# Splitting a kernel's prologue into column chunks and feeding the first projection tile by tile

**Profile.** One profiled execution on the slowest core, in us unless ns is written; L12 is line 12 of the kernel. 1 busy time (PEld: TensorE's weight loads), 2 busy tenths in 40 slices (PEclk: granted clock), 3 DMA queues, 4 the chain that ended last, 5 costly groups with the idle time before them and its releaser, 6 DMA issues.

```text
span 646.9 us, 10920 instructions; the slowest of 8 cores (626.5 to 646.9 us)
## 1 busy us (share of the span) xinstructions
PE 573.2 (89%) x4610; PEld 454.1 (70%) x4610; DVE 414.7 (64%) x595; ACT 305.2 (47%) x476; POOL 52.7 (8%) x72
## 2 busy tenths in 40 slices
PE   6876899999996998996849999989981799999897
PEld 5534778888784786993438888867761688888665
DVE  4486827446854984959737677657681576674864
ACT  4416011266039148483226666446651465563753
POOL 0505520000000000004002000000030000000000
PEclk8788799999998999997959999989997699999999
DMA  8999669799699879999997988498289339885961
GB/s 233 337 318 342 211 205 300 279 287 340 228 292 340 277 277 316 335 349 295 221 257 251 288 276 264 160 313 293 67 267 296 118 87 289 267 272 155 328 235 41
DMA packets 53265, 166.71 MB, mean 258 GB/s; under 512 B 3508, under 2 KB 13108, under 8 KB 45984
## 3 DMA queue, kind: packets, MB, share of 16 engines
q1 hardware_dynamic: 48832, 155.85, 74.2%
q0 software_dynamic: 4240, 9.99, 6.6%
q10 hardware_dynamic: 144, 0.17, 0.1%
HBM read 165.28 MB, written 0.70 MB: 257 GB/s over the span
## 4 chain that ended last, share of the span: by engine, by line
PE 67%; DMA 20%; DVE 4%; ACT 3%; SPq 2%; issue 2%; POOL 1%; DVEq 0%
PE bank L500 14%; PE bank L501 13%; PE bank L502 13%; DMA ring<-in_l_w_in 9%; DMA spread<-mod_rows 9%; PE bank L560 6%; PE bank L678 6%; PE bank L485 4%; PE bank L572 3%; DMA ring<-in_l_ffn_w_out 3%; PE bank L544 3%; PE bank L515 2%; SPq L428 1%; SPq L437 1%; DVE h_lo L1158 1%
## 5 line engine op out<-in xcount | busy, mean ns | idle before, releaser
L1292 DVE TENSOR_TENSOR w_lo<-ring,w_hi 128x1024 fp32r<-128x1024 f32 (+1 forms) x140 | 158.2, 1161 | 65.8 <-ACT w_hi L885 65.5
L885 ACT ACTIVATE w_hi<-ring 128x1024 fp32r<-128x1024 f32 (+1 forms) x140 | 136.8, 1007 | 86.7 <-DMA ring<-in_l_ffn_w_in 33.5
L500 PE MATMUL bank<-w_hi,hT_hi 128*128 128x512 f32 (+1 forms) x192 | 75.4, 393 | 2.9 <-DVE hT_lo L1298 2.9
L502 PE MATMUL bank<-w_lo,hT_hi 128*128 128x512 f32 (+1 forms) x192 | 74.0, 386 | 0.0
L501 PE MATMUL bank<-w_hi,hT_lo 128*128 128x512 f32 (+1 forms) x192 | 73.9, 385 | 0.0
L560 PEld LDWEIGHTS bank<-u,ring 128*128 128x128 f32 x512 | 67.0, 193 | 7.7 <-issue 4.2
L560 PE MATMUL bank<-u,ring 128*128 128x146 f32 (+1 forms) x512 | 68.8, 296 | 2.4 <-DMA ring<-in_gate_w 2.1
L500 PE MATMUL bank<-h_hi,ring_split 128*128 128x350 f32 x168 | 61.2, 364 | 4.2 <-DVE h_lo L1158 3.4
L485 PE MATMUL bank<-ring,cond 128*32 128x512 f32 x384 | 47.3, 626 | 9.7 <-DVE rows L1062 5.6
L501 PE MATMUL bank<-h_hi,ring_split 128*128 128x350 f32 x168 | 55.5, 330 | 0.0
L502 PE MATMUL bank<-h_lo,ring_split 128*128 128x350 f32 x168 | 55.4, 330 | 0.0
(11 more groups left out here) (165 smaller groups left out, 821.0 us busy)
## 6 DMA issues: line engine op xcount, KB each, us to landing
ring<-in_l_mod_w SPq DMA_DIRECT2D x24, 2048.0 KB, 17.2
ring<-in_l_ffn_w_in SPq DMA_DIRECT2D x20, 2048.0 KB, 16.5
ring<-in_l_ffn_w_out SPq DMA_DIRECT2D x10, 2048.0 KB, 14.7
ring<-in_gate_w SPq DMA_DIRECT2D x8, 2048.0 KB, 14.6
spread<-mod_rows POOLq DMA_DIRECT2D x10, 512.0 KB, 18.4
h<-in_x_slots SPq DMA_DIRECT2D x8, 525.0 KB, 12.2
ring<-in_l_w_in SPq DMA_DIRECT2D x4, 1024.0 KB, 15.8
ring<-in_l_w_in SPq DMA_DIRECT2D x2, 2048.0 KB, 19.9
```

Of the source, the lines that this page charges most:

```text
L500: pe.matmul(out, x_hi, hi, start=first, stop=False)
L502: return pe.matmul(out, x_hi, lo, start=False, stop=final)
L885: act.activation(w_hi[:, i % NSPLIT, 0:n], src, ACT.Copy).then_inc(hi_ready, 1)
L1292: dve.tensor_tensor(w_lo[:, i % NSPLIT, 0:n], src, w_hi[:, i % NSPLIT, 0:n].bitcast(F32), ALU.subtract).then_inc(lo_ready, 1)
```

**Starting point.**

| what | value |
|---|---|
| time, median of 2 runs | 656.18 us (650.82 and 661.55) |
| the profiled execution's own time | 648.73 us |
| its span, slowest of 8 cores | 646.9 us (cores: 626.5 to 646.9) |
| PE busy | 573.2 us, 89% |
| DVE busy | 414.7 us, 64% |
| ACT busy | 305.2 us, 47% |
| POOL busy | 52.7 us, 8% |
| DMA | 166.71 MB, mean 258 GB/s |
| chain that ended last | PE 67%, DMA 20%, DVE 4%, ACT 3% |

**Computes.**

```python
def rms_norm(x, g):
    y = x32 * lax.rsqrt(jnp.mean(x32 * x32, axis=-1, keepdims=True) + EPS)
    return y * g
...
    m = jax.nn.silu(cond) @ mod_w + mod_b            # (1024) @ (1024 x 6144)
    sh1, sc1, g1, sh2, sc2, g2 = split(m, 6)
    h = rms_norm(x, mix_pre_g) * (1.0 + sc1) + sh1
    z = h @ w_in                                     # gate branch | recurrent branch
    gate_br, rec = jnp.split(z, 2, axis=-1)
    u = centred_depthwise_conv(rec, conv_w, conv_b)
    hf, sf = rglru_direction(u, wa[0], ba[0], wx[0], bx[0], lam[0], h0[:, 0], False)
    hb, sb = rglru_direction(u, wa[1], ba[1], wx[1], bx[1], lam[1], h0[:, 1], True)
    y = ((hf + hb) * gelu(gate_br)) @ w_out
    x = x + g1 * rms_norm(y, mix_post_g)
    h = rms_norm(x, ffn_pre_g) * (1.0 + sc2) + sh2
    x = x + g2 * rms_norm(swiglu(h, w_in, w_out), ffn_post_g)
```

**Modification.** The first modulation weight is laid out as four column chunks of 2 MB, each with all 1024 input rows and the 256 shift and 256 scale columns of two channel tiles. Recurrent block 0's weight (1 MB) is loaded ahead of them. Scale and shift of tiles 2q and 2q+1 are finished after chunk q, and PE multiplies a tile of `h` into both output halves of block 0 (six banks held) as soon as it is split, tile 0 first, between the chunks' modulations. The sum of squares is taken from single tiles, by token quarters in four groups of 32 output partitions; root and reciprocal act on 263 columns in place of 1050, and four small matmuls spread the result. POOL has no tensor work in the prologue: its pair sums are gone, and its splits are DVE's. Small DVE set-up operations go ahead of the statistics. The order of later modulation slots among recurrent blocks and gates, and of their rows on DVE, is changed, with none dropped or added. The same bytes of weights are read.

```diff
-    for what in ("rec 0", "mod", "mod", "rec 1", "mod", "mod", "rec 2", "mod", "rec 3", "mod", "gates 0", "mod", "gates 1", "mod",
-                 "rec 4", "mod", "rec 5", "mod", "mod", "gates 2", "mod", "gates 3", "mod",
-                 "rec 6", "mod", "mod", "rec 7", "gates 4", "mod", "gates 5", "mod", "mod", "mod", "gates 6", "gates 7",
-                 "branch 0", "mod"):
+    for what in ("rec 2", "mod", "rec 3", "mod", "mod", "mod", "gates 0", "gates 1", "mod", "mod",
+                 "rec 4", "mod", "rec 5", "mod", "gates 2", "mod", "gates 3", "mod", "mod",
+                 "rec 6", "mod", "rec 7", "gates 4", "mod", "mod", "gates 5", "mod", "mod", "gates 6", "mod", "gates 7", "mod",
+                 "branch 0", "mod", "mod"):
...
-    mixer = mod_items(0, 0)
+    mixer = [("rec", 0)] + [("cmod", q) for q in range(CHUNKS)]
...
+            def slot_stats(k):
+                ...
+                pe.wait_ge(squared, k + 1)
+                for j, (t0, t1) in enumerate(TOKENS):
+                    last = pe.matmul(out[32 * j:32 * (j + 1), 0:t1 - t0], ones[:, 0:32], squares[:, k % 4, t0:t1],
+                                     start=k == 0, stop=k == KT - 1)
...
+            def chunk_modulation(q):
+                out = claim(pe, ("cmod", q))
+                pe.wait_ge(cond_ready, 1)
+                w = weights(pe, ("cmod", q))
+                for k in range(KT):
+                    for j in range(4):
+                        last = pe.matmul(out[32 * j:32 * (j + 1), 0:P], cond[:, k:k + 1].to_broadcast([P, 32]),
+                                         w[:, k * SEG + j * P:k * SEG + (j + 1) * P], start=k == 0, stop=k == KT - 1)
+                last.then_inc(ready, 1)
+
+            def chunk_columns(q):
+                out = claim(pe, ("cols", q))
+                pe.wait_ge(chunk_rows_ready, q + 1)
+                pe.matmul(out[:, 0:4], rows[:, 0, q * P:(q + 1) * P], ident[:, 0:P:32], start=True, stop=True).then_inc(ready, 1)
...
-            slot_stats(KT // 2 - 2)
-            slot_stats(KT // 2 - 1)
-            modulation(0, 0, range(3))
-            ...
-            modulation(0, 0, [3])
-            first_columns()
-            warm_up(ident, PAUSE, bank[bank_of(("pos", 6, 2))])
+            for k in range(KT - 3, KT):
+                slot_stats(k)
+            ...
+            spread_rstd()
+            warm_up(ident, PAUSE, bank[bank_of(("pos", 6, 0))])
+
+            def first_channels(k):
+                for j in range(2):
+                    recurrent(0, j, [k])
+
+            chunk_modulation(0)
+            chunk_columns(0)
+            warm_up(ident, PAUSE, bank[bank_of(("pos", 6, 0))])
+            for q in range(1, CHUNKS):
+                chunk_modulation(q)
+                first_channels(2 * q - 2)
+                chunk_columns(q)
+                first_channels(2 * q - 1)
+            first_channels(KT - 2)
+            first_channels(KT - 1)
...
+            split_rec(0)
+            for j in range(4):
+                taken(dve, ("rstd", j))
+            norm_slots(0)
+            norm_slots(1)
+            for q in range(CHUNKS):
+                chunk_rows(q)
+                if q:
+                    norm_slots(2 * q + 1)
+                unit = ("cols", q)
+                src = take(dve, unit)
+                dve.tensor_copy(cols[:, :].rearrange("p (h k) -> p h k", h=2)[:, :, 2 * q:2 * q + 2], src[:, 0:4].rearrange("p (h k) -> p h k", h=2)
+                                ).then_inc(freed[bank_of(unit)], 1)
+                taken(dve, unit)
+                if q + 1 < CHUNKS:
+                    norm_slots(2 * q + 2)
+                for k in (2 * q, 2 * q + 1):
+                    if k < KS:
+
+                        dve.wait_ge(h_ready, k + 1)
+                        link(dve.tensor_scalar(h[:, k, :], h[:, k, :], cols[:, KT + k:KT + k + 1], cols[:, k:k + 1], ALU.mult, ALU.add))
+                        dve.tensor_tensor(h_lo[:, k, :], h[:, k, :], h_hi[:, k, :].bitcast(F32), ALU.subtract).then_inc(low_ready, 1)
```

More of the change, by code:

```diff
@@ L45 @@
 KS, KSW = 7, 7 * LB
[L46 to L49, removed]
+TOK = (NCOL + 3) // 4
+TOKENS = [(t, t + TOK) for t in (0, TOK, 2 * TOK, NCOL - TOK)]
+CHUNKS = 4
 PARTS = ((0, SEG, 0), (SEG, D, 0), (D, PK, 1))
@@ L59 @@
 C_ID, C_GRP, C_RECMASK, C_AM, C_OHF, C_OHB, C_ONE = 0, 128, 256, 286, 302, 318, 334
-NCONST = 337
+C_FIRST = 337
+NCONST = C_FIRST + 128
 V_C, V_GA, V_GX, V_LAM, V_STATE, V_CONVW, V_CONVB = 0, 8, 72, 136, 200, 216, 248
@@ L129, in ffn @@
         return out + [("hid", layer, NSTEP - 1, 0), ("hid", layer, NSTEP - 1, 1)]
-    return ([("pos", k, c) for k in range(KT) for c in range(CT)] + [("stat", c) for c in range(CT)] + [("mod", 0, 0), ("cols",)]
-            + mixer + y("wout") + halves(0) + ffn(0, "wout")
+    chunks = [("cmod", 0), ("cols", 0)] + [(kind, q) for q in range(1, CHUNKS) for kind in ("cmod", "cols")]
+    return ([("pos", k, c) for k in range(KT) for c in range(CT)] + [("stat",)] + [("rstd", j) for j in range(4)] + chunks
+            + [("rec", 0, j, c) for j in range(2) for c in range(CT)] + mixer
+            + y("wout") + halves(0) + ffn(0, "wout")
             + y("down0") + [("post", "down0"), ("pre", "pool")] + [("pooled", i) for i in range(3)]
@@ L144, in last_reads @@
 def last_reads():
-    steps = mod_items(0, 0) + MIXER + ITEMS[len(items_in_order()[0]):]
+    steps = [("cmod", q) for q in range(CHUNKS)] + [("rec", 0, 1)] + MIXER + ITEMS[len(items_in_order()[0]):]
     at = {x: i for i, x in enumerate(steps)}
@@ L168, in banks @@
 def banks():
-    held, out, turn = [0] * 8, {}, 0
+    held, out, turn = [0] * 8, {}, 3
     for u in UNITS:
-        if u[0] == "mod":
+        if u[0] in ("mod", "cmod", "stat"):
             b = 7
-        elif u[0] == "stat":
-            b = 4 + u[1]
+        elif u[0] == "rstd":
+            b = 3 + u[1]
+        elif u[0] == "cols":
+            b = 6
+        elif u[:2] == ("rec", 0):
+            b = CT * u[2] + u[3]
         else:
-            b = turn % (4 if u[0] == "pos" else 7)
+            b = turn % 7
             turn += 1
@@ L407, in source @@
                             .rearrange("(k p) n -> p k n", p=P), 2)
+                if kind == "cmod":
+                    return a["first_mod_w"][x[1]].rearrange("p (k n) -> p k n", k=1), 1
                 if kind == "rec":
@@ L463, in position, with spread_rstd @@
                               start=True, stop=True).then_inc(ready, 1)
[L465 to L475, removed]
+            def slot_stats(k):
+                if k == 0:
+                    claim(pe, ("stat",))
+                out = bank[bank_of(("stat",))]
+                pe.wait_ge(squared, k + 1)
+                for j, (t0, t1) in enumerate(TOKENS):
+                    last = pe.matmul(out[32 * j:32 * (j + 1), 0:t1 - t0], ones[:, 0:32], squares[:, k % 4, t0:t1],
+                                     start=k == 0, stop=k == KT - 1)
+                last.then_inc(*((stat_read, 1) if k < KT - 1 else (ready, 1)))
+            def spread_rstd():
+                pe.wait_ge(rstd_ready, 1)
+                pe.wait_ge(const_landed, 16)
+                for j, (t0, t1) in enumerate(TOKENS):
+                    out, v = claim(pe, ("rstd", j)), slice(32 * j, 32 * (j + 1))
+                    pe.matmul(out[:, 0:t1 - t0], firsts[v, :], token_rstd[v, 0:t1 - t0], start=True, stop=True).then_inc(ready, 1)
+            def chunk_modulation(q):
[11 more added lines that the diff above has]
+                pe.matmul(out[:, 0:4], rows[:, 0, q * P:(q + 1) * P], ident[:, 0:P:32], start=True, stop=True).then_inc(ready, 1)
             def modulation(layer, b, parts=range(4)):
@@ L488, in modulation @@
                     last.then_inc(*((used, 1) if i < 3 else (ready, 1)))
[L490 to L496, removed]
             def products(out, x_hi, x_lo, hi, lo, first, final):
@@ L502, in products, with recurrent @@
                 return pe.matmul(out, x_hi, lo, start=False, stop=final)
-            def recurrent(n, j):
+            def recurrent(n, j, tiles=range(KT)):
                 w = weights(pe, ("rec", n))
                 parts = ring_split[:, RING_SLOTS[ITEM["rec", n]][0], :]
-                pe.wait_ge(*((rec_split, n) if n else (first_split, 1)))
+                pe.wait_ge(rec_split, n + 1)
                 def product(c, k):
                     out, v = bank[bank_of(("rec", n, j, c))][:, 0:CW], slice(c * CW, (c + 1) * CW)
-                    first, final, e = k == K_ORDER[0], k == K_ORDER[-1], k * LB + j * P
+                    first, final, e = k == 0, k == KT - 1, k * LB + j * P
                     if k < KS:
@@ L517, in product @@
                         last.then_inc(ready, 1)
[L519 to L528, removed]
+                if n == 0:
+                    for k in tiles:
+                        if k == 0:
+                            for c in range(CT):
+                                claim(pe, ("rec", n, j, c))
```

(106 more changed lines are left out.)

17 lines of the change are left out of this document (9 added, 8 removed).

**Forecast.** The prologue was taken as bound first by DMA, with PE the limit after the change. A gain of 18 to 19 us less 4 us for waits left about 14 us from near 652 us: 638 us, range 626 to 650.

**Outcome.** Change in run time: +1.1%.

The changed kernel took 658.09 us (median of 12 runs, 654.88 to 669.58) against 651.36 us for the kernel before (11 runs). The ratio of the two is 1.0114, with a 95% interval of 1.0074 to 1.0154: about 1% slower, where about 14 us faster was forecast. In some executions of any of these kernels the cores of a die show a lower granted clock and the time is some per cent longer; medians and ranges here are of all runs, ratios and intervals only of the undisturbed ones. The profiled execution took 658.21 us; its slowest core is core 7 with a span of 656.4 us.

A forecast was written before the change was run, and what follows sets the result against it.

The forecast's parts named there:

- the prologue's gain: Prologue through block 0: first normalisation about 35 us, four chunks end near 66, last products near 72, 18 to 19 us gained.
- the gain passes through: After the prologue: PE is the limit, so the 18 to 19 us gained should mostly pass through.
- the step on DMA: From 70 to 100 us: DMA, busy 0.59, has about 12 us idle as room to bring the same slots sooner.
- 4 us for waits on slots further on: Behind the prologue: 4 us taken off the gain, leaving about 14 us.
- The way out: DVE and PE wait at each chunk and the new slot order starves the ring: 659 us; no chance of its own.
- the first half: Prologue chunks: DVE and PE wait for each other at each chunk, at PE's low clock; no size of its own.
- The second half: Behind the prologue: the new order of modulation slots starves the ring later; no size of its own.
- the band within 2%: Whole kernel: time within 2% of the kernel before, chance 0.41; faster by over 2% 0.55, slower 0.04.

**Why the prediction was wrong.**

**The main cause.** The change has two parts, and the second one, the new order of the later modulation slots (with their rows on DVE), costs more than the new prologue gains. The kernel took 1.0114 of the time before (658.09 against 651.36 us). With the old order put back and the new prologue kept, the kernel took 0.9858 of the time before (0.976 to 0.9957) where the change took 1.0114; with the new order alone on the old prologue it took 1.0433 (1.0348 to 1.0519). So the order costs about 2.6% beside the new prologue (1.0114 / 0.9858; roughly 1 to 4% by the ends of the two intervals) and 4.3% beside the old one. The new prologue is worth 1.4% with the old order and 3.1% with the new one (1.0114 / 1.0433).

**Nearly right: the prologue's gain.** The prediction put the first normalisation at about 35 us (34.96), a chunk at 7.5 to 8 us (8.1), and the end of recurrent block 0 near 72 us against 90.7 before. It came at 75.2 us: 15.5 us gained in place of 18 to 19. The clearest miss there is the end: the last chunk waited for the products of tile 4 before its columns (64.7 us), then ScalarE and DVE in turn, and 6.7 us of products came after that.

**Only in part right: the gain passes through.** The prediction said that PE is the limit afterwards, so that the gain should mostly arrive. With the old order put back, a lead of 15.5 us at the end of block 0 was 12.5 us at the gate branch, 8.7 at the feed-forward and about 9 in the time (1.4% of 651; 3 to 16 by the interval). So even then the waits further on took about 6 us and not 4. A delay of PE does arrive: with about 14 us of empty products put behind block 0 of the changed kernel, its profiled execution took 12.1 us more. That does not make PE the limit, since those products also held up the weight loads (72.4 MB by 270 us in place of 77.4).

**Wrong: the step on DMA.** The prediction read that DMA was idle for 12 us between 70 and 100 us, called it room, took off 4 us for waits on slots further on, and gave the new order no cost of its own. But idle DMA is no room if nobody can ask for a load. A slot of the ring of five is free only when PE has used it up. The old order used up two modulation slots between the halves of block 0 and two before block 1; the new one starts block 1 at once, with a single slot between its halves. From 70 to 100 us the queue that asks for weights could then ask for two loads, with 13.4 us of waiting for PE between them; with the old order it asked for five. DMA moved 172 GB/s in that stretch in the changed kernel (median of eight cores), 316 with the old order put back, 88 with the new order on the old prologue and 212 in the kernel before. By 270 us DMA had moved 77.4 MB in place of 82.9 with the old order, a debt of 5.5 MB, 4.3 of them from this stretch. In place of the 4 us, the order alone put the feed-forward's first product for the left-over rows 17.7 us later (356.4 against 338.7 us).

**Where the debt is paid.** Between gate branch and feed-forward, everything is asked for at once: the last modulation slots, `w_out`, the window and spread rows from GpSimd's queue and the first feed-forward weights. The new order also puts a second modulation slot behind the branch, ahead of these loads' turn. PE waited 7.6 to 15.2 us for `w_out` on the eight cores, which it did on none before, and ScalarE got the first feed-forward weight at 332.1 us in place of 303.6 on the slowest cores. The branch began 9.7 us earlier than before and the feed-forward 9.1 us later. Of these 19 us about 14 are more idle time of PE and 6 are more busy time, with one modulation slot more and a granted clock of 0.81 in place of 0.88. That the feed-forward waits for bytes, and not for an order of waits among engines, was shown by loading the last four modulation slots by half, with all engine work kept: 4.2 MB less brought the feed-forward 18.3 us forward and the ratio to 0.9852. Moving just one of the two slots ahead of the branch brought the ratio to 1.0025.

**The way out was named and not weighed.** The prediction's strongest way to the other side was that DVE and PE wait for each other at each chunk, at a low clock, and that the new order of slots starves the ring, at 659 us. The time was 658.09, but the closeness is in part luck: the first half did not happen (from 35 to 75 us PE was busy 38.2 of 40 us at a granted clock of 0.99 on the slowest core), and 3 us on top of the prediction's own start of 652 would be 655 and not 659. The second half is what happened. It had no chance and no price of its own: the sum takes the new order as free, and the order's use of the ring was not followed. A time of 659 us lies in the band within 2%, which had 0.41.

**What stays open.** Several slots and DVE's rows changed places together. One slot behind the branch is 0.9% of the 2.6%. Four slots moved to behind block 0, taken from around block 1, only moved the idle stretch from 70 to 100 us on to 100 to 130 (0.93 and 0.52 on one core) and left the feed-forward where it was. How the rest divides among slots and rows was not separated, nor was the order of DVE's rows changed alone. The ratio of the kernel with the new prologue and old order rests on two runs, 637 and 642 us; its interval ends short of 1, but the size of the gain is the least certain number here.

**What to carry to other kernels.**

Where weights go through a ring of a few slots, read an order of work as a schedule of releases: a long stretch of PE that frees no slot is a hole in the load stream, and what it leaves unloaded is waited for at the next place where many bytes are wanted at once. Before counting idle DMA as room, ask which instruction would free the slot for it. A busy share of the slowest core alone can mislead: here it showed 0.56 against 0.59 where the medians of the eight cores were 0.49 and 0.64. And if a change speeds up one stage and reorders the others, price the two parts apart, for they can outweigh each other.

**What the runs showed of the hardware.**

DVE's subtraction of two 128x1050 tensors took 2.16 us while GpSimd worked on tensors of its own and 1.25 us once it did not; a one-tensor scale and shift, 0.83 us alone, took up to 2.96 us beside GpSimd. This is from DVE's timeline of the kernel before, core 6:

```profile
59.58 2.16 DVE L1158 TENSOR_TENSOR h_lo<-h,h_hi 128x1050 fp32r<-128x1050 f32 x1
61.66 2.96 DVE L1157 TENSOR_SCALAR h<-h,cols 128x1050 f32<-128x1050 f32 x1
...
69.71 1.25 DVE L1158 TENSOR_TENSOR h_lo<-h,h_hi 128x1050 fp32r<-128x1050 f32 x1
70.88 0.83 DVE L1157 TENSOR_SCALAR h<-h,cols 128x1050 f32<-128x1050 f32 x1
```

The first two ran beside GpSimd's splits, the last two after them. GpSimd's timeline of the same core:

```profile
58.96 1.67 POOL L1443 TENSOR_SCALAR h<-h,cols 128x1050 f32<-128x1050 f32 x1
60.72 3.33 POOL L1444 TENSOR_TENSOR h_lo<-h,h_hi 128x1050 fp32r<-128x1050 f32 x1
```

The operation of 2.96 us ended at 64.6 us, just behind GpSimd's of 60.72 to 64.05. The Trainium skill, page "SBUF — State Buffer", section "SBUF: two separate sides", has it that the port pair shared by DVE and GpSimd is an exclusive lock, held for a whole instruction, which DVE operations take in a two-port mode, or with two SBUF inputs against a GpSimd operation that reads SBUF. The trace agrees in that both operations took longer, with 2.16 against 1.25 us and 2.96 against 0.83 us.

A load's time to landing said little about its size: the 2 MB feed-forward weights landed in 26.4 us (median) in the kernel before and in 37.0 us in the changed one, both from 240 to 345 us. That more had been asked for ahead of them fits this, but was not tested by itself.
